# Two consecutive rows of the experts' output weights on each partition, in a one-core kernel of three transformer layers with expert stages

**Profiler page.** One profiled execution on the slowest core, in us unless ns is written; L12 is line 12 of the kernel. 1 busy time (PEld: TensorE's weight loads), 2 busy tenths in 40 slices (PEclk: granted clock), 3 DMA queues, 4 the chain that ended last, 5 costly groups with the idle time before them and its releaser, 6 DMA issues.

```text
span 2308.6 us, 31137 instructions
## 1 busy us (share of the span) xinstructions
PE 1954.2 (85%) x12198; PEld 1184.9 (51%) x12198; DVE 697.0 (30%) x1719; ACT 374.9 (16%) x813; POOL 41.7 (2%) x47
## 2 busy tenths in 40 slices
PE   4989997899999996699966998888884976789995
PEld 2446645666656553344533655445552754466652
DVE  2665524311111111761554211011113375331111
ACT  2124411000000001211421010000002122101111
POOL 0000000000000001100000000000001000000001
PEclk9999997899999998899977999999997997799997
DMA  8527402599999997712834799999996445469993
GB/s 268 195 100 245 158 37 104 208 419 419 418 418 420 418 418 278 273 66 83 309 154 185 307 419 419 419 418 419 419 418 224 153 148 217 164 242 419 420 418 137
DMA packets 175041, 656.37 MB, mean 284 GB/s; under 512 B 21624, under 2 KB 27231, under 8 KB 134014
## 3 DMA queue, kind: packets, MB, share of 16 engines
q1 hardware_dynamic: 155328, 621.44, 67.9%
q10 hardware_dynamic: 17342, 25.65, 3.2%
q0 software_dynamic: 2304, 8.39, 1.1%
HBM read 629.22 MB, written 26.21 MB: 284 GB/s over the span
## 4 chain that ended last, share of the span: by engine, by line
PE 58%; DMA 19%; DVE 10%; SPq 7%; ACT 3%; issue 2%; POOL 1%; ACTq 0%; POOLq 0%; DVEq 0%
DMA ring<-in_w_dram 14%; PE PS L974 10%; PE PS L797 8%; SPq L339 7%; PE PS L950 7%; PE PS L1015 6%; PE PS L904 5%; DMA ring<-in_w_up_e_dram 4%; PE PS L982 4%; PE PS L722 3%; PE PS L856 3%; PE PS L826 2%; PE PS L841 2%; PE PS L877 1%; PE PS L1021 1%
## 5 line engine op out<-in xcount | busy, mean ns | idle before, releaser
L974 PE MATMUL PS<-ring,WK 128*64 128x256 f32 x3968 | 449.0, 381 | 40.8 <-DMA ring<-in_w_dram 38.1
L974 PEld LDWEIGHTS PS<-ring,WK 128*64 128x64 f32 x3968 | 276.6, 137 | 196.4 <-DMA ring<-in_w_dram 55.9
L1917 DVE TENSOR_TENSOR WK<-PS,WK 128x256 f32<-128x256 f32 x80 | 33.9, 424 | 823.2 <-PE PS L974 673.0
L950 PE MATMUL PS<-WK,QT 128*128 128x128 f32 x2048 | 247.6, 282 | 18.2 <-DVE WK L1882 18.2
L1015 PE MATMUL PS<-ring,WK 128*64 128x512 f32 x1008 | 239.2, 618 | 27.4 <-DMA ring<-in_w_dram 25.2
L950 PEld LDWEIGHTS PS<-WK,QT 128*128 128x128 f32 x2048 | 238.5, 196 | 36.0 <-DVE WK L1882 18.7
L797 PE MATMUL PS<-ring,HT 128*128 128x512 f32 x512 | 223.7, 592 | 0.0
L1215 ACT ACTIVATE V<-PS 128x512 f32<-128x512 f32 (+2 forms) x104 | 68.9, 663 | 908.8 <-PE PS L1015 657.4
L797 PEld LDWEIGHTS PS<-ring,HT 128*128 128x128 f32 x512 | 95.4, 190 | 111.0 <-issue 111.0
L1015 PEld LDWEIGHTS PS<-ring,WK 128*64 128x64 f32 x1008 | 73.6, 141 | 152.4 <-issue 143.6
L1908 DVE COPY WK<-PS 128x1024 f32<-128x1024 f32 x48 | 58.8, 1224 | 208.7 <-PE PS L950 208.7
(11 more groups left out here) (279 smaller groups left out, 1663.2 us busy)
## 6 DMA issues: line engine op xcount, KB each, us to landing
ring<-in_w_dram SPq DMA_DIRECT2D x374, 1024.0 KB, 22.6
ring<-in_w_mod_dram SPq DMA_DIRECT2D x48, 1024.0 KB, 7.3
ring<-in_w_gate_e_dram SPq DMA_DIRECT2D x30, 1024.0 KB, 16.5
ring<-in_w_up_e_dram SPq DMA_DIRECT2D x30, 1024.0 KB, 18.7
ring<-in_w_down_e_dram SPq DMA_DIRECT2D x30, 1024.0 KB, 19.1
ring<-in_w_ada_dram SPq DMA_DIRECT2D x24, 1024.0 KB, 7.4
ybuf<-V ACTq DMA_DIRECT2D x128, 128.0 KB, 5.8
ring<-in_w_in_c_dram SPq DMA_DIRECT2D x12, 1024.0 KB, 14.2
```

The source lines that it names most:

```text
L950: ins = pe.matmul(PS[:, B_T + k // 4, (k % 4) * P:(k % 4) * P + P], lhsT=Q4[:, t, k * P:(k + 1) * P], rhs=PICK[:, t, :], start=(t == 0), s ...
L974: ins = pe.matmul(PS[64 * h:64 * h + 64, B_H1 + g, 0:256], lhsT=XT[:, k, 64 * par:64 * par + 64], rhs=wv[:, k, 256 * h:256 * h + 256], sta ...
```

**Old kernel.**

| what | value |
|---|---|
| time, median of 3 | 2307.66 us (2306.74 to 2309.69) |
| profiled execution: time, span | 2310.4 us, 2308.6 us |
| TensorE busy | 1954.2 us, 85% |
| VectorE busy | 697.0 us, 30% |
| ScalarE busy | 374.9 us, 16% |
| weight queue (q1) | 155328 packets, 621.44 MB, 67.9% of 16 engines |
| all DMA | 656.37 MB, mean 284 GB/s, 134014 of 175041 packets under 8 KB |
| chain that ended last | PE 58%, DMA 19%, DVE 10%, SyncE's queue 7% |

**Task.**

```python
def hier_moe(h, w_group, b_group, w_expert, b_expert, w1, w3, w2):
    ...
    weights = g_prob * e_prob / jnp.sum(e_prob, axis=-1, keepdims=True)
    expert_id = g_idx * EXPERTS_PER_GROUP + e_idx
    ...
    def expert_block(args):
        xb, e = args
        return (jax.nn.silu(xb @ w1[e]) * (xb @ w3[e])) @ w2[e]
    ...

def hier_moe_2(h, w_group, b_group, w_expert, b_expert, w_gate_e, w_up_e, w_down_e):
    ...
    for e in range(N_EXPERTS_2):
        a = jax.nn.silu(h @ w_gate_e[e]) * (h @ w_up_e[e])
        y = y + gates[:, e:e + 1] * (a @ w_down_e[e])
    return y
```

**Patch.** The output weights are loaded with two consecutive rows on a partition: in each half of a tile, partition p gets rows 2p and 2p+1 of 256, which is one run of 8 KB, where it got rows p and 128+p, two runs of 4 KB. This holds for the ring tiles (`load`) and for the tiles held for the last step (`hold`), for both hidden widths. To match, the multiply on VectorE that forms the activated product writes it in another order: the even hidden columns to the first 128 columns of AH and the odd ones to the second 128, so that it reads both operands with a stride of two elements. What TensorE does stays as it is. The overflow path, for experts with more than 64 tokens, keeps its own loads and its own multiply.

```diff
             def hold(self, eng, e, r):
                 a, b = self.home(r)
                 if r == 2 and not self.small:
-                    src = self.w[2][e].rearrange("(k p) n -> p k n", p=P)
-                    parts = [(x.rearrange("p (k n) -> p k n", k=2), src[:, 2 * h:2 * h + 2, :]) for h, x in enumerate((a, b))]
+                    src = self.w[2][e].rearrange("(h p j) n -> p h (j n)", h=2, p=P)
+                    parts = [(x, src[:, h, :]) for h, x in enumerate((a, b))]
...
                 else:
-                    parts = [(x.rearrange("p (k n) -> p k n", k=2), self.w[2][2 * e + q].rearrange("(k p) n -> p k n", p=P))
-                             for q, x in enumerate((a, b))]
+                    parts = [(x, self.w[2][2 * e + q].rearrange("(p j) n -> p (j n)", p=P)) for q, x in enumerate((a, b))]
...
             def load(self, eng, slot, e, r):
...
                 if r == 2 and not self.small:
-                    src = self.w[2][bass.ds(e, 1)].rearrange("o (k p) n -> p (o k) n", p=P)
-                    dst = dst.rearrange("p (k n) -> p k n", k=4)
-                    parts = [(dst[:, a:a + 2, :], src[:, a:a + 2, :]) for a in (0, 2)]
+
+                    src = self.w[2][bass.ds(e, 1)].rearrange("o (h p j) n -> p h (o j n)", h=2, p=P)
+                    parts = [(dst[:, 2048 * h:2048 * h + 2048], src[:, h, :]) for h in range(2)]
...
                 else:
-                    dst = dst.rearrange("p (k n) -> p k n", k=4)
-                    parts = [(dst[:, 2 * q:2 * q + 2, :],
-                              self.w[2][bass.ds(e * 2 + q, 1)].rearrange("o (k p) n -> p (o k) n", p=P))
+                    parts = [(dst[:, 2048 * q:2048 * q + 2048],
+                              self.w[2][bass.ds(e * 2 + q, 1)].rearrange("o (p j) n -> p (o j n)", p=P))
                              for q in range(2)]
...
-                dve.tensor_tensor(AH[:, 0:256], PS[:, B_H3, 0:256], S1[:, 0:256], ALU.mult).then_inc(sem(mo.s("a")), 1)
+
+                by_row = lambda x: x.rearrange("p (n j) -> p j n", j=2)
+                dve.tensor_tensor(AH[:, 0:256].rearrange("p (j n) -> p j n", j=2), by_row(PS[:, B_H3, 0:256]), by_row(S1[:, 0:256]),
+                                  ALU.mult).then_inc(sem(mo.s("a")), 1)
```

**Effect.** Change in run time: -0.46%.

The changed kernel takes 2299.93 us (median of 5 runs, 2295.46 to 2304.39) where the kernel before takes 2309.69 us beside it (2306.74 to 2316.01). The ratio is 0.9954 with a 95% interval of 0.9936 to 0.9972: faster by 0.46%, 6.5 to 14.8 us. The profiled execution has a span of 2298.4 us, against 2308.6 us.

A forecast was written before the change was run, and what follows sets the result against it. The prediction took weight transfers to bound long stretches of the three expert stages. A gain of 64 x 0.32 = 20 us, less 3 us for gaps that stay, gave 2291 us, range 2281 to 2306.

The forecast's parts named there:

- What bounds the stages: Expert stages: weight transfers are the limit, DMA share 1.01 and 1.02, 15.7 us an expert; TensorE's 14.6 us step leaves room.
- The cause: Output weights, a third of an expert's 6.3 MB: packets of 8 KB instead of 4 KB make their transfer faster.
- The size of the term: Output weights, 2.1 MB an expert: 5.22 us before and 4.90 us after, 0.32 us less an expert.
- the reading of dips: Inside the full-DMA plateau: dips of 403 and 396 GB/s were taken for 4 KB tiles, estimated at 402 against 428.
- The four rows that the forecast used: Rates inside the plateau: 403 and 396 GB/s some 15 us apart, 434 and 431 between them.
- The forecast's other sign of packet length: From 200 to 260 us: 2 KB rows move 254 GB/s, 353 at full share, against 411 in the mix.
- How many steps gain: About 27 experts of the first stage, 29 of the second, some 8 steps of the third gain 0.32 us.
- 3 us taken off for gaps: Deduction from the 20 us gain for gaps that stay.
- The multiply: VectorE, every second element, 424 ns of a 14 us step: even doubled, adds 0.4 us only where TensorE is the limit.
- The other side: Dips are token stores, 8 KB rows gain nothing, strided multiply and new byte order cost a little: 2313 us; slower 0.08.

**Why the prediction was right, and why the gain came out at about half.**

The forecast was faster, at 2291 us (17 us less than the 2307.66 us known then); the kernel took 2299.93 us, 9.8 us less than the kernel before beside it.

**What bounds the stages: right.** The forecast took the expert stages for bound by the transfers of the weights, with TensorE having room. In the second stage the share of the 16 DMA engines is full before and after (1.02), and the wait for weights comes back every 15.64 us an expert before and every 15.50 us after. TensorE's own step of the first stage, 14.6 us, is shorter than the 15.55 us that an expert takes there after the change, and in the second stage TensorE is busy for 264 of 300 us.

**The cause: right, and shown.** The gain comes from the number of packets: loading the output weights in runs of 8 KB and not of 4 KB leaves queue 1 with 134848 packets for the same bytes where it had 155328. With the new order of rows and the strided multiply kept but the packets put back to 4 KB, the kernel took 2308.91 us beside 2308.96 us before. With the output weights in 2 KB packets in the old order it took 2329.91 us, and with the up and gate weights, which the change doesn't touch, cut from 8 KB to 4 KB it took 2329.32 us. Over these kernels, with packets from 2 to 8 KB, a packet costs 8 to 10 ns of one engine's time beside its bytes.

**The size of the term: wrong, 2.4 times too large.** The forecast priced an expert's output weights at 402 GB/s before and 428 GB/s after, 0.32 us an expert. The chain of waits gives 0.12 to 0.14 us. The failed step is the reading of dips in stretches of 1.5 us, 396 and 403 GB/s against 431 and 434, as the rates of 4 KB and of 8 KB packets. Most of that swing is something else: the changed kernel, which has no 4 KB weight packets in the second stage, swings too (the last two figures of a row are the DMA share and GB/s).

```profile
1612.00:1613.50 1.50, 1.50 (x16) 1.01 (x14) 0.00 (x0) 0.38 (x1) 0.00 (x0) 1.00 0.97 404
...
1621.00:1622.50 1.50, 1.50 (x12) 1.01 (x13) 0.60 (x1) 0.00 (x0) 0.00 (x0) 1.00 0.96 399
...
1627.00:1628.50 1.50, 1.50 (x18) 0.99 (x16) 0.00 (x0) 0.39 (x1) 0.00 (x0) 1.00 1.05 437
```

In 1.5 us the engines start only some 77 packets of 8 KB, and the view counts a packet's bytes where it starts: 399 GB/s x 1.5 us is 73 of them and 437 GB/s is 80. Three or four packets either way make that swing, and the DMA share of the same rows swings with it, 0.96 against 1.05. The four rows that the forecast used lie near the ends of such a swing: of the two dips, the one of 403 GB/s started 117 packets of 4 KB among 61 of the token stores, and the one of 396 started 40 packets of 8 KB beside 65 of 4 KB. They are 13.5 us apart, and the 431 GB/s comes after both and not between them.

Averaged over many stretches, the packets do show the size. These are all stretches of 1.5 us of two expert stages (from 480 and from 1420 us on) in which one size of weight packet carries at least nine tenths of the bytes, worked out from the packets in the traces:

| weight packets | kernel | stretches | mean GB/s |
|---|---|---|---|
| 2 KB | output weights in 2 KB packets | 63 and 29 | 390 and 395 |
| 4 KB | before | 59 and 21 | 411 and 412 |
| 8 KB | before | 130 and 104 | 422 and 422 |
| 8 KB | after | 214 and 160 | 423 and 423 |

At 411 and 422 GB/s an expert's 2.1 MB of output weights take 0.13 us less, which is what the chain shows; at the forecast's 402 and 428 they take 0.32 us less. The single stretches of the row of 8 KB packets before still run from 396 to 448 GB/s. The forecast's other sign of packet length, 254 GB/s at share 0.72 from 200 to 260 us (353 at full share), isn't the price of 2 KB packets alone either: there 8 KB packets took 359 ns in the mean too, where they took 313 to 314 ns in the expert stages.

The durations of the single packets would have given nearly the same before the change was made. Those of queue 1, over the whole kernel before:

```
packet   count    most frequent   median
2048 B   52480    84 ns            85 ns
4096 B   41728    159 ns           159 ns
8192 B   40960    309 ns           312 ns
```

By the most frequent durations two packets of 4 KB take 318 ns and one of 8 KB 309 ns: 9 ns less for each pair. An expert has 256 such pairs, so 256 x 9 ns / 16 engines = 0.14 us. Other averages give 6 to 12 ns a pair (the medians 6, the means of the second stage 8.5, those of the first 12), or 0.10 to 0.19 us. The forecast's rates amount to 20 ns a pair.

The most frequent durations lie on a line: 4096 bytes more take 150 ns, 2048 bytes more 75 ns, both 27.3 GB/s an engine or 437 GB/s for 16, and what is left over is 9 ns a packet. The Trainium skill's page "DMA: Bandwidth & Descriptors", section "Where 436 GB/s comes from", puts the ceiling of the 16 ports at 435 GB/s, and the slope agrees with it. The same section has a limit of about 358 GB/s binding between HBM and SBUF; the loads of this kernel, which runs on one core, ran above that at 419 to 424 GB/s, and the measurement decides here. The same page's section "Why small descriptors are slow (HBM only)" names a fixed overhead of about 3 cycles a packet and 32 bytes of descriptor metadata for each operation; at that page's 850 MHz and 32 bytes a cycle I estimate 5 ns from it, so the trace agrees in kind and measures 9 ns.

**How many steps gain: wrong the other way.** The forecast gave the third stage only half of its 16 steps, which it took for only partly full: over the stretch from 2150 to 2270 us the DMA share is 0.94. That stretch runs past the end of the stream. Cut where the stream ends, the kernel before reads:

```profile
2060.00:2250.00 190.00, 180.20 (x1386) 116.71 (x1384) 34.40 (x61) 22.50 (x37) 0.00 (x0) 1.00 1.02 417
...
2150.00:2260.00 110.00, 100.20 (x784) 68.44 (x782) 17.47 (x31) 12.53 (x21) 0.00 (x0) 1.00 1.01 413
2150.00:2270.00 120.00, 110.20 (x858) 73.68 (x858) 19.89 (x35) 13.94 (x23) 0.00 (x0) 1.00 0.94 383
2260.00:2270.00 10.00, 10.00 (x76) 5.23 (x76) 2.42 (x4) 1.41 (x2) 0.00 (x0) 1.00 0.20 52
```

From 2060 to 2250 us the engines are full (share 1.02), and 417 GB/s over 190 us are the weights of 12 to 13 steps and not of 8. With the forecast's own counts for the first two stages, 27 x 0.12 + 29 x 0.14 + 12.6 x 0.14 us make 9 us, against 9.8 us measured. So part of the error was offset by chance: the price too high by 2.4 times, the count of the third stage too low, and 3 us taken off for gaps that the runs don't show.

**The multiply: right.** VectorE's multiply, which reads every second element in the changed kernel, was forecast to cost next to nothing. It took 425 ns with a stride of two and 424 ns without.

**The other side: not borne out.** It was that 8 KB packets gain nothing and the dips are the token stores. The first half is refuted by the kernels with other packets. The second half finds nothing in the trace of the changed kernel: in its second stage the 63 stretches of 1.5 us with token stores in them moved 422.6 GB/s in the mean, and the 137 without moved 422.6 as well. In the kernel before, the first stage says the same (418.6 with and 418.3 without); in its second stage the stores fall together with the 4 KB packets (413.2 with and 420.7 without), which is how a dip could be taken for either. A kernel with the stores taken away was not tried.

**What to carry to other kernels.**

Where the DMA engines are busy all of the time, cut the number of packets: a cost of 9 ns a packet is 5.7% of a 4 KB packet's 159 ns, and halving the packets of a third of the bytes gave about 1% more bandwidth in the expert stages (419 to 423 GB/s in the second) and 0.46% of the whole time. A permutation of the contracted dimension that is absorbed in an operation that runs anyway (here in the operands of an elementwise multiply, 425 ns against 424) bought the longer runs for nothing. Take such a price from the durations of single packets, from stretches of hundreds of microseconds or from the mean of many short ones, never from single rates over stretches in which only some tens of packets start, and end a stretch where the stream ends.

**What the runs showed of the hardware.**

The line of the most frequent packet durations (9 ns and 27.3 GB/s an engine) holds from 2 KB to 8 KB. At full share packets of 2, 4 and 8 KB moved 390 to 395, 411 to 412 and 422 to 424 GB/s, and the last figure is the same with and without token stores among them.

SyncE's issuing instruction can hold its queue for microseconds (327 ns at the least, 11.7 us at the most in these rows), and the chain of waits then names the queue and not the transfer. The issues of the first two stages' weights (duration min/median/max, ns), before, after, with output weights in 2 KB packets, and with up and gate weights in 4 KB packets:

```profile
L339 SPq DMA_DIRECT2D ring<-in_w_dram x374: 327/1206/8009, 234.8 to 1718.0; - x187
```

```profile
L337 SPq DMA_DIRECT2D ring<-in_w_dram x374: 327/333/2658, 233.9 to 1706.6; - x187
```

```profile
L338 SPq DMA_DIRECT2D ring<-in_w_dram x374: 327/526/11656, 232.5 to 1739.6; - x187
```

```profile
L340 SPq DMA_DIRECT2D ring<-in_w_dram x374: 372/2190/5742, 233.2 to 1740.2; - x187
```

The queue's share of the chain was 7% before, 2% after, 15% with the 2 KB packets and 19% with the up and gate weights in 4 KB packets. That looks as if the change had freed a bottleneck in issuing. It hadn't: the engines were full before it as well, and the last two kernels take the same time (2329.91 and 2329.32 us) with medians of 526 and 2190 ns. That the hold comes from earlier transfers leaving no room in the queue, and so from the number of packets waiting, is argued from these rows and wasn't tried by itself.
